# The output gate summed by VectorE in SBUF, the fillings reordered, and fourteen more landing places for the last stages

**Profile.** The page is one execution under the profiler, slowest core; times in us unless marked ns, Lnnn a source line. Parts: engine busy times, 40 slices in busy tenths (PEclk is TensorE's granted clock), DMA queues, the critical chain, the costliest instruction groups (busy, mean ns, idle before and its releaser), DMA issues.

```text
span 1070.9 us, 17358 instructions; the slowest of 8 cores (1058.9 to 1070.9 us)
## 1 busy us (share of the span) xinstructions
PE 967.2 (90%) x6584; PEld 682.9 (64%) x6584; DVE 507.1 (47%) x937; ACT 449.2 (42%) x971; POOL 531.2 (50%) x503
## 2 busy tenths in 40 slices
PE   2776777899999999999999999999999998999887
PEld 0221145778787877878787876886555555777654
DVE  1012463445546455455546485336302117448766
ACT  1231133435354454545454565443311113447664
POOL 2002154756667676858676687567310128532221
PEclk9988988899999999999999999999999999999989
DMA  9998953454555554545556477667763665679996
GB/s 248 290 301 280 320 163 108 118 151 111 162 138 164 148 150 138 158 137 148 152 130 174 128 208 224 164 186 211 218 213 121 186 205 153 148 216 277 268 288 203
DMA packets 137605, 200.99 MB, mean 188 GB/s; under 512 B 11293, under 2 KB 63766, under 8 KB 136884
## 3 DMA queue, kind: packets, MB, share of 16 engines
q1 hardware_dynamic: 129024, 184.59, 59.9%
q10 hardware_dynamic: 8052, 14.66, 4.6%
q0 software_dynamic: 448, 0.65, 0.5%
HBM read 197.20 MB, written 2.66 MB: 187 GB/s over the span
## 4 chain that ended last, share of the span: by engine, by line
PE 67%; DMA 15%; DVE 7%; POOL 5%; issue 3%; ACT 2%; SPq 0%; ACTq 0%; POOLq 0%
PE ps L1843 29%; PE ps L1867 15%; DMA wide_raw<-in_ada_w 9%; PE ps L1588 3%; PE ps L1838 3%; PE ps L1828 3%; DMA raw<-in_w_out 3%; POOL wlo L557 3%; PE ps L1530 2%; PE ps L1862 2%; PE ps L1659 2%; DVE wlo L557 1%; PE ps L1646 1%; ACT whi L550 1%; DVE H L557 1%
## 5 line engine op out<-in xcount | busy, mean ns | idle before, releaser
L557 POOL TENSOR_TENSOR wlo<-raw,whi 128x512 fp32r<-128x512 f32 x213 | 289.8, 1370 | 272.4 <-ACT whi L550 271.6
L1843 PE MATMUL ps<-whi,H 128*128 128x512 f32 x892 | 328.9, 416 | 18.4 <-DVE wlo L557 10.5
L550 ACT ACTIVATE whi<-raw 128x512 fp32r<-128x512 f32 x340 | 208.2, 632 | 218.9 <-DMA raw<-in_w_in 97.5
L1843 PEld LDWEIGHTS ps<-whi,H 128*128 128x128 f32 x892 | 169.9, 191 | 89.0 <-issue 21.4
L557 DVE TENSOR_TENSOR wlo<-raw,whi 128x512 fp32r<-128x512 f32 x127 | 106.6, 844 | 163.6 <-ACT whi L550 163.0
L1843 PE MATMUL ps<-wlo,H 128*128 128x512 f32 x446 | 177.1, 397 | 0.0
L1867 PE MATMUL ps<-H,whi 128*128 128x512 f32 x352 | 120.4, 424 | 1.3 <-POOL wlo L557 1.3
L557 POOL TENSOR_TENSOR Ol<-raw,Oh 128x512 fp32r<-128x512 f32 x69 | 94.2, 1374 | 43.3 <-ACT Oh L550 43.2
L1828 PE MATMUL ps<-wide_raw,cz 128*32 128x512 f32 x256 | 70.5, 718 | 43.1 <-DMA wide_raw<-in_ada_w 41.6
L1843 PEld LDWEIGHTS ps<-wlo,H 128*128 128x128 f32 x446 | 85.5, 192 | 12.2 <-issue 0.5
L1495 POOL TENSOR_TENSOR H<-xT,H 128x512 fp32r<-128x512 f32 x12 | 17.9, 1495 | 114.1 <-ACT H L851 114.1
(11 more groups left out here) (298 smaller groups left out, 1549.8 us busy)
## 6 DMA issues: line engine op xcount, KB each, us to landing
raw<-in_w_in SPq DMA_DIRECT2D x384, 256.0 KB, 3.3
wide_raw<-in_ada_w SPq DMA_DIRECT2D x64, 512.0 KB, 9.4
raw<-in_ada_w SPq DMA_DIRECT2D x64, 256.0 KB, 4.2
raw<-in_w_out SPq DMA_DIRECT2D x40, 256.0 KB, 8.0
raw<-in_w_proj_a SPq DMA_DIRECT2D x24, 256.0 KB, 4.2
raw<-in_w_proj_b SPq DMA_DIRECT2D x20, 256.0 KB, 6.5
sig<-in_x ACTq DMA_DIRECT2D x4, 1024.0 KB, 11.9
gA<-in_w_out SPq DMA_DIRECT2D x12, 256.0 KB, 7.8
```

The costliest lines, as they stand in the source:

```text
L550: act.activation(by_block(part(n, 0)), by_block(landing(n)), ACT.Copy).then_inc(s["hi"], 1)
L557: eng.tensor_tensor(by_block(part(n, 1)), by_block(landing(n)), by_block(part(n, 0)).bitcast(F32), ALU.subtract).then_inc(s[sem], 1)
L1843: ins = mm(out, x, part(n, low), start=first and m == 0, stop=final and m == 2)
```

**Old kernel.**

- Time, median of 3 (lowest to highest): 1071.15 us (1070.54 to 1073.3)
- The profiled execution, its time and its span: 1072.74 us, 1070.9 us
- PE busy, PEld busy: 967.2 us (90%), 682.9 us (64%)
- DVE, ACT, POOL busy: 507.1 (47%), 449.2 (42%), 531.2 us (50%)
- L1838 PE, ps<-raw,cz, x128: 38.4 us
- DMA moved: 200.99 MB, 188 GB/s on average

**Computes.**

```python
mod = silu(c) @ ada_w + ada_b                      # ada_w is 2048 x 6144
shift, scale, gate = jnp.split(mod, 3, axis=-1)
h = rms_norm(x, norm_w) * (1 + scale[:, None, :]) + shift[:, None, :]
z = h @ w_in                                       # q|k|v and gates of branch A, q,k,v and gate of B, m_a, m_b
...                                                # o_a: gated delta rule; o_b: band attention, 8 heads of 128 each
merged = jax.nn.sigmoid(m_a) * (o_a @ w_proj_a) + jax.nn.sigmoid(m_b) * (o_b @ w_proj_b)
y = x + gate[:, None, :] * (merged @ w_out)
```

**Modification.** The products of the gate leave TensorE. VectorE multiplies each gate slot where it landed by a column of `cv` (silu(c), one value per partition) and adds it to a sum of 128 x 512 in SBUF; one matmul with ones per group of 16 slots then sums over the partitions. Two sums alternate. The fillings are reordered: most `kv` slots now have one filling and one gate slot behind them, where there were two fillings; `own` 13 comes behind the first half of `proj_a`. Parts of the tiles of h whose last reader is the window serve as fourteen landing places for the slots after it, used first by the first fourteen, whose loads SyncE issues within the last stretch of the window, and then in turn with the ten. Behind the window GpSimd takes 4 of 12 low parts where it took 2. Three of the four stores of y are issued four places later.

```diff
+LATE_LANDINGS = 14
+LANDINGS = RAW_MORE + LATE_LANDINGS
...
-    fill = block("own", 12) + block("own", 13)
-    for c in range(4):
-        fill += block("gate", c)
-    for j in range(4):
-        fill += block("proj_a", j, HEADS)
-    counts = [2] * 52 + [1] * 8 + [0] * 4
-    for c in range(4):
-        end = 24 + 8 * c
-        counts[end] -= 1
-        counts[end + 1] += 1
-    slots += mixed([slot for b in range(4) for slot in block("kv", b)], fill, counts) + fill
+    fill = block("own", 12) + block("proj_a", 0, HEADS) + block("proj_a", 1, HEADS) + block("own", 13)
+    gates = [slot for c in range(4) for slot in block("gate", c)]
+    for i, slot in enumerate(slot for b in range(4) for slot in block("kv", b)):
+        fills = 1 if i < 24 or 28 <= i < 36 or 38 <= i < 54 else 0
+        count = 2 if 24 <= i < 28 else 0 if i in (28, 29) or i >= 62 else 1
+        slots += [slot] + fill[:fills] + gates[:count]
+        del fill[:fills], gates[:count]
+    for j in (2, 3):
+        slots += block("proj_a", j, HEADS)
...
-WIDTH = [4 if slot[0] == "kv" or (slot[0] == "unit" and slot[2] < 2) else 1 for slot in SLOTS]
...
 WINDOW_END = LAST_SLOT["kv", 3]
-LAND_IN = {"middle": range(RAW), "tail": (*range(RAW), 6, 7, 10, 11)}
-ADA_ROUNDS = [0] * RAW + [len(range(r, len(ADA), ADA_RING)) for r in range(ADA_RING)]
+LAND_IN = {"middle": range(RAW), "tail": (*range(RAW_MORE, LANDINGS), *range(RAW), 6, 7, 10, 11)}
...
 for at in range(len(SLOTS)):
     ring = LAND_IN["middle" if at <= WINDOW_END else "tail"]
...
 SPLIT = [slot[0] != "gate" for slot in SLOTS]
+USED = [sum(SPLIT[:n + 1]) for n in range(len(SLOTS))]
...
-        while end < len(SLOTS) and end <= n + LEAD[PLACES[n]] and PART_BEFORE[end] < n:
+        while end < len(SLOTS) and USED[end] <= USED[n] + LEAD[PLACES[n]] and PART_BEFORE[end] < n:
...
+    for k in range(LATE_LANDINGS):
+        n = WINDOW_END + 1 + k
+        order.remove(n)
+        order.insert(order.index(AT["kv", 3, min(k + H_FREE, KT - 1)]) + 1 + max(0, k + H_FREE - KT + 1), n)
...
-POOL_SHARE = [9, 7, 2]
+POOL_SHARE = [9, 7, 4]
...
+        over = ExitStack()
+        late_raw = sb("late_raw", [P, KT, 2, N], where=over)
+        over.close()
...
+        gsum = [mrow[:, :], cz[:, :, :].rearrange("p k n -> p (k n)")]
+        SPREAD_AT = [PLACE[AT["kv", i // KT, i % KT]] for i in (27, 37, 56, 63)]
...
         def landing(n):
 
+            if LAND[n] >= RAW_MORE:
+                return late_raw[:, LAND[n] - RAW_MORE, :, 2 * P:4 * P]
             return start_raw[LAND[n]]
...
-                    sp.wait_ge(s["used"], LAND_BEFORE[n] + 1)
+                    sp.wait_ge(s["gate_sum"], GATED[LAND_BEFORE[n]])
+                if n > WINDOW_END and LAND[n] >= RAW_MORE:
+                    if LAND_BEFORE[n] < 0:
+                        sp.wait_ge(s["used"], USED[AT["kv", 3, LAND[n] - RAW_MORE]])
+                    sp.dma_start(landing(n), source(slot).rearrange("p (h n) -> p h n", h=2)).then_inc(arrival(n)[0], 16)
+                    return
...
-            def gate_row(c):
-                def go():
-                    dve.wait_ge(s["used"], LAST_SLOT["gate", c] + 1)
-                    if c:
-                        dve.wait_ge(s["gate_ps"], c)
-                    dve.tensor_copy(mrow[:, :], ps[:, NAT, :]).then_inc(s["gate_row"], 1)
-                return go
+            def gate_part(n, c, k):
+                dve.wait_ge(*arrival(n))
+                total = gsum[c % 2]
+                if k == 0:
+                    if c >= 2:
+                        dve.wait_ge(s["gate_ps"], c - 1)
+                    dve.tensor_scalar(total, landing(n), col(cv, k), None, ALU.mult).then_inc(s["gate_sum"], 1)
+                    return
+                dve.wait_ge(s["gate_sum"], GATED[n] - 1)
+                stt(total, landing(n), col(cv, k), total, ALU.mult, ALU.add).then_inc(s["gate_sum"], 1)
...
-            steps += [(end_of("gate", c), gate_row(c)) for c in range(4)] + [(end_of("gate", c) + 4, gate_add(c)) for c in range(4)]
+            steps += [(SPREAD_AT[c] + 5, gate_add(c)) for c in range(4)]
...
+                if slot[0] == "gate":
+                    gate_part(n, *slot[1:])
...
             def gate_spread(c):
                 def go():
-                    pe.wait_ge(s["gate_row"], c + 1)
-                    mm(bank(NAT), ones[:, :], mrow[:, :], start=True, stop=True).then_inc(s["gate_ps"], 1)
-                return go
-            steps += [(end_of("gate", c) + 3, gate_spread(c)) for c in range(4)]
+                    pe.wait_ge(s["gate_sum"], KT * (c + 1))
+                    if c < 2:
+                        pe.wait_ge(s["mrg_a"], c + 1)
+                    elif c == 2:
+                        pe.wait_ge(s["own_free"], 14)
+                    else:
+                        pe.wait_ge(s["gate_sb"], c)
+                    mm(bank(NAT), ones[:, :], gsum[c % 2], start=True, stop=True).then_inc(s["gate_ps"], 1)
+                return go
+            steps += [(SPREAD_AT[c], gate_spread(c)) for c in range(4)]
...
-            def gate_slot(n, c, k):
-                if k == 0 and c == 0:
-                    pe.wait_ge(s["own_free"], 14)
-                if k == 0 and c:
-                    pe.wait_ge(s["gate_sb"], c)
-                j = k % 4
-                mm(ps[32 * j:32 * j + 32, NAT, :], cz[:, k, :], landing(n), start=k < 4, stop=k >= KT - 4).then_inc(s["used"], 1)
...
                 if k == 0 and b == 13:
-                    pe.wait_ge(s["own_free"], 13)
+                    pe.wait_ge(s["gate_sb"], 2)
...
                 if k == 0 and j == 0:
+                    pe.wait_ge(s["own_free"], 13)
+                if k == 0 and j == 1:
+                    pe.wait_ge(s["gate_sb"], 1)
+                if k == 0 and j == 2:
                     pe.wait_ge(s["gate_sb"], 4)
-                if k == 0 and j in (1, 2):
-                    pe.wait_ge(s["mrg_a"], j)
                 if k == 0 and j == 3:
...
-                if SPLIT[n]:
-                    pe.wait_ge(s[LOW[n][0]], LOW[n][1])
-                else:
-                    pe.wait_ge(*arrival(n))
+                if not SPLIT[n]:
+                    continue
+                pe.wait_ge(s[LOW[n][0]], LOW[n][1])
```

More of the change, by code:

```diff
@@ L111 @@
 AT = {slot: n for n, slot in enumerate(SLOTS)}
-WIDTH = [4 if slot[0] == "kv" or (slot[0] == "unit" and slot[2] < 2) else 1 for slot in SLOTS]
+WIDTH = [0 if slot[0] == "gate" else 4 if slot[0] == "kv" or (slot[0] == "unit" and slot[2] < 2) else 1 for slot in SLOTS]
 PLACE = [sum(WIDTH[:n]) for n in range(len(SLOTS) + 1)]
@@ L120 @@
 WINDOW_END = LAST_SLOT["kv", 3]
-LAND_IN = {"middle": range(RAW), "tail": (*range(RAW), 6, 7, 10, 11)}
-ADA_ROUNDS = [0] * RAW + [len(range(r, len(ADA), ADA_RING)) for r in range(ADA_RING)]
+LAND_IN = {"middle": range(RAW), "tail": (*range(RAW_MORE, LANDINGS), *range(RAW), 6, 7, 10, 11)}
+ADA_ROUNDS = [0] * RAW + [len(range(r, len(ADA), ADA_RING)) for r in range(ADA_RING)] + [0] * LATE_LANDINGS
 LAND, LAND_VALUE, LAND_BEFORE = [], [], []
@@ L125 @@
     ring = LAND_IN["middle" if at <= WINDOW_END else "tail"]
-    place = ring[at % len(ring)]
+    place = ring[at % len(ring) if at <= WINDOW_END else (at - WINDOW_END - 1) % len(ring)]
     LAND_BEFORE.append(max([n for n in range(at) if LAND[n] == place], default=-1))
@@ L132 @@
 SPLIT = [slot[0] != "gate" for slot in SLOTS]
+USED = [sum(SPLIT[:n + 1]) for n in range(len(SLOTS))]
+GATED = [n + 1 - USED[n] for n in range(len(SLOTS))]
 PART, PART_BEFORE, PLACES = [], [], []
@@ L158 @@
 SPLIT_END = split_ends()
+H_FREE = 5
 def load_order():
@@ L276 @@
 kT_ps kT bias_load bias qk p_max p_exp p_inv pt_ps pt pv on_b otb_ps
-gate_row gate_ps gate_sb gb_load mrg_a mrg mT_ps m_hi m_lo x_tail0 x_tail1 y_sb y_out0 y_out1 cs_ps cs_sb cs_out
+gate_sum gate_ps gate_sb gb_load mrg_a mrg mT_ps m_hi m_lo x_tail0 x_tail1 y_sb y_out0 y_out1 cs_ps cs_sb cs_out
 """.split()
@@ L302, in hybrid_layer @@
         s = {n: ctx.enter_context(nc.semaphore(n)) for n in SEMAPHORES}
-        landed = [ctx.enter_context(nc.semaphore(f"landed{r}")) for r in range(RAW_MORE)]
+        landed = [ctx.enter_context(nc.semaphore(f"landed{r}")) for r in range(LANDINGS)]
         ada_landed = landed[RAW:RAW + ADA_RING]
@@ L325, in hybrid_layer @@
         cz = sb("cz", [P, KT, 32])
+        cv = sb("cv", [P, KT])
         gz = [P, HEADS, T]
@@ L357, in hybrid_layer @@
         wba = sb("wba", [P, KT, 32], where=begin)
-        cv, ce = sb("cv", [P, KT], where=begin), sb("ce", [P, KT], where=begin)
+        ce = sb("ce", [P, KT], where=begin)
         vrow = sb("vrow", [P, 2, P], where=begin)
@@ L477, in by_block, with for_split @@
             return ap if len(ap.shape) == 3 else ap.rearrange("p (a n) -> p a n", n=P)
+        def for_split(ap, n):
+            if LAND[n] < RAW_MORE:
+                return by_block(ap)
+            if ap.shape[1] == 2:
+                return ap.rearrange("p h (b n) -> p h b n", n=P)
```

(25 more changed lines are left out.)

**Forecast.** TensorE was taken to set the pace in the window, DMA behind it: 1071.2 - 33.4 (gate matmuls) - 8.3 (their weight waits) - 9 (late places) + 9 (new stalls) = 1029.5 us; predicted 1030, between 1016 and 1050.

**Outcome.** Run time went down by 1.5%.

The changed kernel took 1058.76 us, median of five runs (1054.24 to 1086.75), against 1071.15 us before; the ratio is 0.9851, with a 95% interval of 0.9824 to 0.9878. It is faster by 1.5%, some 12 to 16 us, and 29 us slower than forecast. The highest of the five runs was a disturbed one, which the ratio leaves out.

What follows compares the result with a forecast made beforehand.

Steps and rivals of the forecast that it cites:

- the new stalls in the window: In the window: the same bytes in less time through six landing places, VectorE waiting in order for gate slots; plus 9 us.
- The gate matmuls: On TensorE's chain in the window: 6.8% of the 491 us read, 33.4 us, all of which goes.
- the waits for their weights: On TensorE's chain in the window: waits for the gate's own weights, 1.7%, 8.3 us, all of which go.
- VectorE's sums beside the chain: In the window: 64 VectorE operations of 128 x 512, an estimated 44 us in some 250, beside the chain.
- The fourteen late places: Behind the window: fourteen slots landed earlier, some 13 us at 271 GB/s, taken as 9 us because the window's end becomes DMA-bound.
- The path to a slower kernel: VectorE's waits for late gate slots pass to TensorE, 52 us, nothing won behind the window: 1082 us; slower given 0.03.

**Why the prediction was wrong.**

The direction was right. The time, 1030 us forecast and 1058.8 measured, was not. Two steps failed: the new stalls in the window, put at 9 us, took 18.9, and the stretch behind the window, forecast 9 us shorter, became 2.6 us longer.

**The main cause.** The change took TensorE's gate matmuls out of the window of 64 kv slots, as intended, but the gain was limited by how far ahead the weights can be loaded. Gate slots kept their turns in a ring of six landing places, and each place became free only when VectorE, in order behind other work, had summed it; the same bytes had to come in less time as well. With neither gate loads nor places, but all of VectorE's 64 operations, the kernel took 1028.7 us, and the window 251.0 us on the slowest core instead of 281.5. Leaving out the gate's bytes alone (its places held as before) gave 1041.4 us. In mean windows over the cores: 296.3 us before, 273.5 after, 262.0 without the bytes, 250.8 without bytes and places. So bytes and places cost 11.5 and 11.2 us of the window. The places were not tried with the bytes kept, so how the 11.2 us divides when both are there is open; both kernels also spare VectorE the wait for the gate slots' arrival. Against the forecast this makes 9.9 us of the miss. A part of the same size, 11.6 us, lies behind the window, where GpSimd's larger share slowed VectorE and TensorE waited for the last gate addition.

**The gate matmuls, 33.4 us, and the waits for their weights, 8.3 us.** Borne out as a sum; the two were not measured apart. Before the change the mean window took 296.3 us; less 41.7 that is 254.6, and 250.8 us was measured with neither gate loads nor their places.

**New stalls, put at 9 us.** This step failed. The mechanism was named (six places, VectorE waiting in order for gate slots), its size was not worked out. The mean window took 273.5 us, which is 18.9 us of stalls above those 254.6: it gained 22.8 us where 32.7 was forecast. The loss comes unevenly: of the window's four quarters of 16 kv slots on the slowest core, the two with K's attention steps took 82.0 and 78.1 us, the one between them 60.7. In one of the stalls a late kv slot (8.53 us to landing, issued 0.8 us after a load of 1 MB from another queue) held VectorE for 7.58 us, the gate slots behind it held four places, SyncE issued nothing for 9.9 us, and TensorE stood still 7.15 us. Left out entirely was TensorE's clock: in and behind such gaps it was granted at 1.2 GHz, for 34 us of the window where it had been 3.4. Whether the stall starts with the 1 MB load is open, as no run moved it.

**VectorE's sums beside the chain, an estimated 44 us.** Too low, though it did little harm. Sixty of the 64 operations took 61.6 us in the window, 1.03 us each in the mean against 0.75 in the median. With these cut to 8 columns in place of 512 the kernel still took 1051.6 us, and the mean window 267.9 in place of 273.5.

**The fourteen late places, 9 us net behind the window.** The net is borne out, its working is not. Without them the stretch of 112 slots behind the window took 116.3 us in the mean, with them 107.2. The forecast had them win 13 us there and cost the window's end 4; they won 9.1, and the window as a whole, 275.9 us without them and 273.5 with them, showed no cost (its last quarter was 2.1 us longer with them). That the net agrees is in part luck. What failed is the step around it: the forecast had the stretch bound by DMA, and took no notice of what bound it next. GpSimd was given 4 of 12 low parts, and VectorE's subtraction rose from 0.78 to 1.03 us; with 2 of 12 the stretch took 99.0 us, 8 us less, and the kernel ran at 0.9785 of the time before in place of 0.9851. The last gate addition stood right at the window's end behind VectorE's low parts and the evacuation of V, and TensorE waited 5.2 us for it and ran on at half clock; one kv slot earlier, TensorE went on without a gap, the stretch took 101.7 us, and the kernel 1051.7. These two, 8.2 and 5.5 us, took the 9 us and more: the stretch grew from 104.6 to 107.2 us in the mean. They were not put right together, so whether their gains add up is open.

**The slowest core.** The forecast moved all cores alike. In the two profiled executions the slowest core stood 5.3 us above the mean before and 12.6 after. For these two the sum comes out: 9.9 us from the window, 11.6 from behind it and 7.3 from the cores' spread make 28.8, the miss of 29. But the third term is not a steady one: in three more executions of the changed kernel the slowest core stood 7.0 to 8.1 us above the mean, with that mean up to 4.1 us longer, and in 17 more of the kernel before 5.0 to 12.1. That the change makes the cores more uneven is not shown, and no run explains these last 7 us.

The path to a slower kernel, by VectorE's waits passing to TensorE with nothing won behind the window, was the right mechanism, but reached only a part of its 52 us: 18.9 in the mean window.

**What to carry to other kernels.**

When work leaves the engine that sets the pace, ask next how many loads ahead the ring of landing places then reaches, counted in slots which that engine needs: a slot that another engine consumes late, in order, costs the ring a place all that time. Two in-order queues coupled by such a ring turned one late load into a gap of 7.15 us here, and TensorE ran at half clock for 5.9 us behind it. A share moved from VectorE to GpSimd has to be checked by VectorE's mean time for one operation, not by its count; and an addition that the next stage waits for should stand ahead of the evacuation at the stage's end, which was worth 5.5 us here.

**What the runs showed of the hardware.**

VectorE's 128 x 512 subtraction takes 0.68 us at the least. Behind the window it took 0.785 us in the mean with 18 of GpSimd's subtractions in the stretch, and 1.035 with 36; GpSimd's own took 1.46 us in the mean in the first case and 1.51 in the second. The Trainium skill, "SBUF — State Buffer", section "SBUF: two separate sides", says that the two engines share a port pair which goes as an exclusive lock to whichever starts first when a VectorE operation has two SBUF inputs and GpSimd reads SBUF; the traces agree in that both slow down, VectorE by far the more, and 18 operations moved to GpSimd saved VectorE no time.

An operation on 8 columns in place of 512 still took 0.227 us in the median, against 0.752.

Loads of the same size landed in 3.3 us in the median at 162 GB/s (700 to 940 us, gate bytes left out) and in 4.5 us at 199 GB/s, with the mean DMA share at 0.57 and 0.74: the time to landing rose while the engines were, in the mean of the stretch, not full.
